# Sums of the last expert half interleaved otherwise, two output quarters weighted on GpSimd, and the meta tokens' load moved behind the first weight chunk

## The chip, the cores and the metric

The kernel runs on one core of a Trainium2 chip. The metric is the device time of one execution in microseconds (us). The time before is 867.6 us, the median of three runs (867.58 to 869.16).

## The reference, cut to what matters

16 learned meta tokens are put in front of 256 tokens of width 2048. One layer follows: a normalised projection into a recurrent group and an attention group, an output projection, and a mixture of 16 experts. The last step is a norm with weights, and only the 256 ordinary rows are given out.

```
h = concatenate([meta, x], axis=1)                       # 16 + 256 rows of 2048
proj = rmsnorm(h, norm1_g) @ w_in                        # first matrix: 2048 x 5120
h = h + concatenate([lru_out, att_out]) @ w_out
for e in range(16):                                      # experts, each 2048 -> 512 -> 2048
    he = silu(xt @ w_gate[e]) * (xt @ w_up[e])
    y = y + gate[:, e:e + 1] * (he @ w_down[e])
out = rmsnorm(h + y, final_norm_g)[:, 16:]               # y * rsqrt(mean(y*y) + eps) * g
```

## The kernel before

All engines run programs written out by hand, one stream each, with semaphores between them. An engine that waits holds up everything behind it in its stream. Nothing reorders the work.

**Opening.** SyncE's queue loads `x` in two pieces (columns 0 to 767, then the rest) into `h_res`, then the first 128 columns of `w_in` in two halves into `raw[0]`, then whole chunks of 1 MB into `raw[1]`, `raw[2]`. ScalarE's queue loads the small parameter rows and, second in its row, the 16 meta rows into `metan`. TensorE transposes `x` (`turn_x`, 16 pieces), the meta rows (16 transposes behind the sixth piece), and then starts the products of the first chunk. Each weight chunk is split by ScalarE into a rounded part `w_hi` and by VectorE into the rest `w_lo`; the activations likewise into `xt_hi` and `xt_lo`. Chunk 0 uses the 256 ordinary columns alone; chunk 1 is the first that needs the meta columns (`xt_lo_ready` at 17, and `hi_ready` at 2). VectorE waits for the transposed meta rows (`rows_turned` at 2) between the two halves of `w_lo[0]`.

**Middle.** 24 chunks for attention, 16 for the recurrence, 16 of `w_out`, routing, and then the experts, two transfers of weights of 1 MB ahead of each two matrix pieces. A transfer starts when TensorE has used the slot that it writes.

**Ending.** The last two experts are A (14) and B (15). B's down projection is made in two halves of the output columns. `half_down(f, b)` is piece f (of four) of half b: four matmuls of 512 columns. `sums_a(m)` and `sums_b(m)` multiply the result, split into `y_hi` and `y_lo`, by the 0/1 matrix `back` that puts each expert's rows back among the tokens; A has four quarters m, B too. In B the quarters are m = 0 and 1 (columns 0 to 1023 of token tiles 0 and 1, from half 0) and m = 2 and 3 (columns 1024 to 2047, from half 1). For each quarter VectorE adds the product times the gate to `h_res` (`add`, line 1409), one after the other. `last_rest(b)` is VectorE's `y_lo` of half b, which sums of that half wait for; ScalarE's `y_hi` of half b (line 965) is in front of it.

ScalarE then squares the four quarters of B in the order m = 0 to 3 (line 970), all of them behind both `y_hi` copies in its stream, and takes a root for each tile. VectorE inverts the root and writes `yout`: `whole(t, j)` is `h_res` times the inverted root times `fgain`, for tile t and column half j. Quarter (0, 0) alone is made in two steps: `h_res` times `fgain` on VectorE (line 1578) and times the inverted root on ScalarE (line 979). SyncE stores the four quarters, 512 KB each. Between the adds VectorE also makes a mean out of the first squares of a tile (line 1585), for which it waits on `y_sq`:

```
for m in range(4):
    if m == 1:
        ...
        last_rest(1)
    add(S, B, m, B, m % 2, m // 2, SUMS[B][m])
    if m > 0 and m < 3:
        t = m - 1
        eng.wait_ge(y_sq, t + 1)
        eng.tensor_scalar(...).then_inc(y_mean, 1)
```

Of the kernel before, what the change touches and what calls it, by code (L numbers as in the profile page):

```python
# [8 lines left out]
P = 128  # L9
D = 2048  # L10
KC = D // P
# [130 lines left out]
def build(nc, x, meta_tokens, norm1_g, w_in, conv_w, conv_b, gate_a_w, gate_a_b, gate_x_w, gate_x_b,  # L142
# [3 lines left out]
    with ExitStack() as ctx:  # L146
# [314 lines left out]
        def _(sp_e):  # L461
# [10 lines left out]
            for i in range(2):  # L472
                cs = slice(i * KC // 2, (i + 1) * KC // 2)
                eng.dma_start(raw[0][:, cs, :], qkv_src(0, 0)[:, cs, :]).then_inc(raw_in[0] if i else x_in[2], 16)
            load_qkv(0, 1)
            load_qkv(0, 2)
# [107 lines left out]

            eng.wait_ge(yout_ready, 1)
            store(0, 1)
            eng.wait_ge(scaled, 1)
            store(0, 0)
            eng.wait_ge(yout_ready, 2)
            store(1, 1)  # L590
            eng.wait_ge(yout_ready, 3)
            store(1, 0)
            eng.wait_ge(out_done, 16 * 2 * NT)

        @block.gpsimd
        def _(eng):
# [78 lines left out]
            looped(eng, step, 1, LB // 2 - 1, lru_pair, 6)  # L675


        @block.scalar
        def _(eng):
            for r, src in ((ROW_G1, norm1_g[0].rearrange("(c p) -> c p", p=P)),  # L680
# [7 lines left out]
                eng.dma_start(params[r:r + src.shape[0], :], src).then_inc(g_in if r == ROW_G1 else params_in, 16)  # L688
                if r == ROW_G1:
                    eng.dma_start(metan[:, :], meta_tokens).then_inc(meta_in, 16)  # L690

# [274 lines left out]
            for m in range(4):  # L966
# [5 lines left out]
                if i == 1:  # L972
# [3 lines left out]
                                   bias=stat[:, YMS + t:YMS + t + 1], scale=1.0 / D).then_inc(y_ms, 1)  # L976
            eng.wait_ge(y_rstd, 1)
            eng.wait_ge(by_gain, 1)
            eng.activation(yout[:, 0, 0:D // 2], yout[:, 0, 0:D // 2], ACT.Copy, scale=stat[:, YRS:YRS + 1]).then_inc(scaled, 1)

        @block.vector
        def _(eng):
# [591 lines left out]
            for m in range(4):  # L1574
                if m == 1:
                    eng.wait_ge(fgain_out, 4)
                    eng.wait_ge(S.added, 4 * B + 1)
                    eng.tensor_tensor(yout[:, 0, 0:D // 2], h_res[:, 0, 0:D // 2], fgain[:, 0:D // 2], ALU.mult)\
                       .then_inc(by_gain, 1)
                    last_rest(1)  # L1580
                add(S, B, m, B, m % 2, m // 2, SUMS[B][m])
                if m > 0 and m < 3:
                    t = m - 1
                    eng.wait_ge(y_sq, t + 1)
                    eng.tensor_scalar(stat[:, YMS + t:YMS + t + 1], stat[:, YSQ + 2 * t:YSQ + 2 * t + 1], 1.0 / D, EPS,
                                      ALU.mult, ALU.add).then_inc(y_mean, 1)
# [16 lines left out]
            whole(1, 1)  # L1603
            whole(1, 0)

        @block.tensor
        def _(eng):
# [27 lines left out]
            for c in range(X_FIRST):  # L1635
                turn_x(c)
            eng.wait_ge(meta_in, 16)
            for c in range(KC):
                ins = eng.transpose(ps[:, 7, c * NM:(c + 1) * NM], metan[:, c * P:(c + 1) * P], ident[0:NM, 0:NM])
            ins.then_inc(rows_turned, 1)  # L1640
            eng.wait_ge(cols_ready, 1)
# [4 lines left out]
            for c in range(TURNED, KC):  # L1646
                turn_x(c)
            eng.wait_ge(hi_first, 1)
            for c in range(KC // 2):
# [453 lines left out]
            def last_two():  # L2103
# [48 lines left out]
                half_down(1, 0)  # L2152
                sums_a(0)
                sums_a(1)
                sums_a(2)
                half_down(2, 0)
                half_down(3, 0).then_inc(y_half, 1)
                sums_a(3)
                half_down(0, 1)
                half_down(1, 1)  # L2160
                sums_b(0)
                half_down(2, 1)
                half_down(3, 1).then_inc(S.pair_used, FC)
                for m in range(1, 4):
                    sums_b(m)
# [47 lines left out]
```

## Time and profile before

| | us |
|---|---|
| median of three runs | 867.6 |
| the profiled execution, its own time | 868.27 |
| span of the profiled execution | 866.4 |
| TensorE busy | 832.3 (96%) |
| VectorE busy | 420.0 (48%) |
| ScalarE busy | 276.6 (32%) |
| GpSimd busy | 46.9 (5%) |
| moved by DMA | 266.42 MB, 307 GB/s over the span |

The span runs from the first to the last instruction that was profiled; 1.87 us of the execution's own time lie outside it. PE is TensorE's matmuls, PEld its weight loads, DVE is VectorE, ACT ScalarE, POOL GpSimd, SP SyncE; a q behind a name is the engine's sequencer, which issues DMAs. An engine's busy share is a mean over stages that have different limits, so the stretches at both ends have to be read by themselves.

### The profile page before, as it was taken

To read this page: it belongs to the slowest core of one execution; us is meant where nothing else is said; L and a number is where in the kernel's file an instruction comes from. 1 tells how busy PE (TensorE), PEld (TensorE's weight loads), DVE (VectorE), ACT (ScalarE), POOL (GpSimd) and SP (SyncE) were. 2 spreads that over 40 slices of the span, in tenths; PEclk is the share of its full clock that TensorE was granted. 3 is DMA by queue.
4 is the path that set the end of the run, shared out by engine and by line. 5 is a ranking of instruction groups with operands and counts; after the bars stand their busy time and mean duration, and the time that the engine had idled before them with its cause. 6 is when DMAs were issued, how large, how long until landed. Compare 5 with 4: busy or idle time off the path is not lost.

```text
span 866.4 us, 12396 instructions
## 1 busy us (share of the span) xinstructions
PE 832.3 (96%) x4968; PEld 547.9 (63%) x4968; DVE 420.0 (48%) x653; ACT 276.6 (32%) x438; POOL 46.9 (5%) x77
## 2 busy tenths in 40 slices
PE   8999999999999999999999999999999999898984
PEld 7999999999999988896443444434443344233331
DVE  5876666667888855647174222322233222312307
ACT  6644444436777643454110111101110111001113
POOL 2200000001322400000000000000000000000000
PEclk9999999999999999999999999999999999999997
DMA  9755555566565479669999999999999999999993
GB/s 251 166 149 144 143 145 146 145 179 178 163 194 158 144 282 341 243 245 394 416 365 419 421 422 419 422 421 422 421 422 421 421 421 421 422 420 421 422 415 137
DMA packets 128064, 266.42 MB, mean 307 GB/s; under 512 B 9634, under 2 KB 93699, under 8 KB 103939
## 3 DMA queue, kind: packets, MB, share of 16 engines
q1 hardware_dynamic: 127810, 265.63, 82.0%
q8 instruction: 31, 0.51, 0.2%
q10 hardware_dynamic: 210, 0.18, 0.1%
q14 instruction: 13, 0.11, 0.0%
HBM read 263.69 MB, written 2.10 MB: 307 GB/s over the span
## 4 chain that ended last, share of the span: by engine, by line
PE 79%; DMA 14%; DVE 3%; ACT 1%; issue 1%; SPq 0%; DVEq 0%; ACTq 0%
PE ps L1978 20%; PE ps L1995 10%; PE ps L1631 9%; PE ps L1626 9%; PE ps L1627 9%; PE ps L1830 7%; DMA w_late<-in_exp_w_up 6%; PE ps L2005 4%; PE ps L1838 3%; DMA w_slot<-in_exp_w_down 3%; DMA w_slot<-in_exp_w_up 3%; PE ps L1940 2%; DMA h_res<-in_x 1%; PE ps L1715 1%; PE ps L1693 1%; DMA raw<-in_w_in 1%
## 5 line engine op out<-in xcount | busy, mean ns | idle before, releaser
L1978 PE MATMUL ps<-w_slot,x_t 128*64 128x512 f32 x960 | 239.7, 600 | 5.6 <-DMA w_slot<-in_exp_w_up 4.9
L1626 PE MATMUL ps<-xt_hi,w_hi 128*128 128x272 f32 (+1 forms) x640 | 162.6, 290 | 1.6 <-ACT w_hi L713 1.6
L1627 PE MATMUL ps<-xt_lo,w_hi 128*128 128x272 f32 (+1 forms) x640 | 159.4, 285 | 0.0
L1978 PEld LDWEIGHTS ps<-w_slot,x_t 128*64 128x64 f32 x960 | 75.5, 136 | 125.8 <-issue 125.1
L987 DVE TENSOR_TENSOR w_lo<-raw,w_hi 128x2048 fp32r<-128x2048 f32 x55 | 125.5, 2285 | 32.3 <-ACT w_hi L695 32.1
L1409 DVE SCALAR_TENSOR_TENSOR h_res<-ps,gates,h_res 128x1024 f32<-128x1024 f32 x60 | 76.8, 1283 | 126.2 <-PE ps L2005 126.2
L695 ACT ACTIVATE w_hi<-raw 128x2048 fp32r<-128x2048 f32 x55 | 105.3, 1915 | 99.2 <-DMA raw<-in_w_in 59.1
L1626 PEld LDWEIGHTS ps<-xt_hi,w_hi 128*128 128x128 f32 x640 | 120.4, 188 | 4.7 <-issue 2.5
L1627 PEld LDWEIGHTS ps<-xt_lo,w_hi 128*128 128x128 f32 x640 | 120.5, 188 | 0.3
L1995 PE MATMUL ps<-w_slot,h_f 128*64 128x512 f32 x424 | 97.8, 606 | 7.8 <-DVE h_f L1441 7.5
L922 ACT ACTIVATE gu_sb<-ps,tok 128x512 f32<-128x512 f32 x16 | 11.0, 688 | 237.7 <-PE ps L1978 237.7
L1631 PE MATMUL ps<-xt_hi,w_lo 128*128 128x272 f32 (+1 forms) x640 | 85.3, 285 | 0.0
L1631 PEld LDWEIGHTS ps<-xt_hi,w_lo 128*128 128x128 f32 x640 | 81.0, 188 | 0.4 <-issue 0.4
L1995 PEld LDWEIGHTS ps<-w_slot,h_f 128*64 128x64 f32 x424 | 35.1, 138 | 59.5 <-issue 47.6
L1402 DVE TENSOR_TENSOR y_lo<-ps,y_hi 128x1024 fp32r<-128x1024 f32 x15 | 18.3, 1223 | 92.7 <-ACT y_hi L916 92.7
L1830 PE MATMUL ps<-w_hi,mix_hi 128*128 128x512 f32 (+1 forms) x144 | 50.8, 368 | 0.0
L1830 PE MATMUL ps<-w_hi,mix_lo 128*128 128x512 f32 (+1 forms) x144 | 50.5, 366 | 0.0
L916 ACT ACTIVATE y_hi<-ps 128x1024 fp32r<-128x1024 f32 x15 | 15.4, 1024 | 96.0 <-PE ps L1995 96.0
L2005 PEld LDWEIGHTS ps<-y_hi,back 64*128 64x128 f32 x120 | 11.2, 183 | 49.2 <-issue 23.5
L900 ACT ACTIVATE x_t<-ps,g2pc 128x256 f32<-128x256 f32 x64 | 25.6, 478 | 25.4 <-PE ps L1940 25.0
L1838 PE MATMUL ps<-w_lo,mix_hi 128*128 128x512 f32 (+1 forms) x144 | 32.7, 369 | 0.0
L1438 DVE SCALAR_TENSOR_TENSOR gu_t<-th,ps 128x256 f32<-128x256 f32 x16 | 6.8, 422 | 52.7 <-ACT th L924 52.7
(292 smaller groups left out, 879.9 us busy)
## 6 DMA issues: line engine op xcount, KB each, us to landing
w_slot<-in_exp_w_gate SPq DMA_DIRECT2D x62, 1024.0 KB, 18.0
w_slot<-in_exp_w_up SPq DMA_DIRECT2D x58, 1024.0 KB, 17.6
w_slot<-in_exp_w_down SPq DMA_DIRECT2D x53, 1024.0 KB, 19.1
raw<-in_w_in SPq DMA_DIRECT2D x39, 1024.0 KB, 5.8
raw<-in_w_out SPq DMA_DIRECT2D x16, 1024.0 KB, 5.1
w_late<-in_exp_w_up SPq DMA_DIRECT2D x6, 1024.0 KB, 17.7
w_late<-in_exp_w_down SPq DMA_DIRECT2D x4, 1024.0 KB, 22.8
w_slot<-in_exp_w_down SPq DMA_DIRECT2D x8, 512.0 KB, 21.2
```

Source lines behind the costliest of these rows:

```text
L695: eng.activation(w_hi[s][:, :, :], raw[s][:, :, :], ACT.Copy).then_inc(hi_ready, 1)
L900: eng.activation(x_row(g, kc), ps[:, (1, 7)[n % 2], j * QUAD * C:(j + 1) * QUAD * C].rearrange("p (u s) -> p u s", u=QUAD), ACT.Copy, scal ...
L987: eng.tensor_tensor(w_lo[s][:, :, :], raw[s][:, :, :], w_hi[s][:, :, :].bitcast(F32), ALU.subtract)\
L1409: return eng.scalar_tensor_tensor(out=h, in0=ps[:, bank:bank + 2, :], scalar=gates[:, t, ds(e, 1)], in1=h, op0=ALU.mult, op1=ALU.add).then ...
L1626: eng.matmul(o, w_hi[s][:, k, :], act_hi[:, k, t0:], start=(k == 0), stop=False, skip_group_check=True)
L1627: eng.matmul(o, w_hi[s][:, k, :], act_lo[:, k, t0:], start=False, stop=False, skip_group_check=True)
L1631: return eng.matmul(ps[:, acc, 0:act_hi.shape[2] - t0], w_lo[s][:, k, :], act_hi[:, k, t0:], start=False, stop=(k == KC - 1), skip_group_c ...
L1830: eng.matmul(o, mix[:, c, t * P:(t + 1) * P], w[:, cols], start=(j + cc + k == 0), stop=False, skip_group_check=True)
L1838: ins = eng.matmul(o, mix_hi[:, c, t * P:(t + 1) * P], w[:, cols], start=False, stop=(j == 3 and cc == 3), skip_group_check=True)
L1978: ins = eng.matmul(ps[side * C:(side + 1) * C, bank, :], x(2 * j + c), w_slot[slots[side]][:, half, c * F:(c + 1) * F], start=(j + c == 0) ...
L1995: ins = eng.matmul(ps[side * C:(side + 1) * C, banks[b], :], h_f[:, f, :], w_slot[slot][:, b, side * F:(side + 1) * F], start=(f == 0), st ...
L2005: ins = eng.matmul(ps[:, bank + side, :], back[rows, t * P:(t + 1) * P], y[rows, i, :], start=(y is y_hi), stop=(y is y_lo))
```

## The change

Four edits, in three places of the program.

1. The meta rows are loaded on SyncE's queue, behind both halves of `raw[0]` and ahead of `raw[1]`, and no longer on ScalarE's queue. TensorE's 16 transposes of them come behind all 16 pieces of `x`.
2. In B's last half and around it TensorE's order is another: `half_down(2, 0)` comes ahead of A's first three sums, `half_down(3, 0)` behind them, and `sums_b(1)` ahead of `half_down(3, 1)`.
3. VectorE makes the add of quarter 1 ahead of `last_rest(1)`.
4. The products of `h_res` and `fgain` for quarters (0, 0) and (1, 0) are made on GpSimd; ScalarE multiplies both by the inverted root. The stores go in the order (0, 1), (0, 0), (1, 1), (1, 0), as before, with the last one behind ScalarE.

```diff
@@ block.sync
                 eng.dma_start(raw[0][:, cs, :], qkv_src(0, 0)[:, cs, :]).then_inc(raw_in[0] if i else x_in[2], 16)
+            eng.dma_start(metan[:, :], meta_tokens).then_inc(meta_in, 16)
             load_qkv(0, 1)
...
-            eng.wait_ge(yout_ready, 1)
-            store(0, 1)
-            eng.wait_ge(scaled, 1)
-            store(0, 0)
-            eng.wait_ge(yout_ready, 2)
-            store(1, 1)
-            eng.wait_ge(yout_ready, 3)
-            store(1, 0)
+            for t in range(NT):
+                eng.wait_ge(yout_ready, t + 1)
+                store(t, 1)
+                eng.wait_ge(scaled, t + 1)
+                store(t, 0)
@@ block.gpsimd
+            eng.wait_ge(fgain_out, 4)
+            for t in range(NT):
+                eng.wait_ge(S.added, 4 * B + t + 1)
+                eng.tensor_tensor(yout[:, t, 0:D // 2], h_res[:, t, 0:D // 2], fgain[:, 0:D // 2], ALU.mult).then_inc(by_gain, 1)
@@ block.scalar
-                if r == ROW_G1:
-                    eng.dma_start(metan[:, :], meta_tokens).then_inc(meta_in, 16)
...
-            eng.wait_ge(y_rstd, 1)
-            eng.wait_ge(by_gain, 1)
-            eng.activation(yout[:, 0, 0:D // 2], yout[:, 0, 0:D // 2], ACT.Copy, scale=stat[:, YRS:YRS + 1]).then_inc(scaled, 1)
+            for t in range(NT):
+                eng.wait_ge(y_rstd, t + 1)
+                eng.wait_ge(by_gain, t + 1)
+                eng.activation(yout[:, t, 0:D // 2], yout[:, t, 0:D // 2], ACT.Copy, scale=stat[:, YRS + t:YRS + t + 1])\
+                   .then_inc(scaled, 1)
@@ block.vector
             for m in range(4):
-                if m == 1:
-                    eng.wait_ge(fgain_out, 4)
-                    eng.wait_ge(S.added, 4 * B + 1)
-                    eng.tensor_tensor(yout[:, 0, 0:D // 2], h_res[:, 0, 0:D // 2], fgain[:, 0:D // 2], ALU.mult)\
-                       .then_inc(by_gain, 1)
+                if m == 2:
                     last_rest(1)
...
             whole(1, 1)
-            whole(1, 0)
@@ block.tensor
             for c in range(X_FIRST):
                 turn_x(c)
-            eng.wait_ge(meta_in, 16)
-            for c in range(KC):
-                ins = eng.transpose(ps[:, 7, c * NM:(c + 1) * NM], metan[:, c * P:(c + 1) * P], ident[0:NM, 0:NM])
-            ins.then_inc(rows_turned, 1)
...
             for c in range(TURNED, KC):
                 turn_x(c)
+            eng.wait_ge(meta_in, 16)
+            for c in range(KC):
+                ins = eng.transpose(ps[:, 7, c * NM:(c + 1) * NM], metan[:, c * P:(c + 1) * P], ident[0:NM, 0:NM])
+            ins.then_inc(rows_turned, 1)
             eng.wait_ge(hi_first, 1)
...
                 half_down(0, 0)
                 half_down(1, 0)
-                sums_a(0)
-                sums_a(1)
-                sums_a(2)
                 half_down(2, 0)
+                for m in range(3):
+                    sums_a(m)
                 half_down(3, 0).then_inc(y_half, 1)
                 sums_a(3)
                 half_down(0, 1)
                 half_down(1, 1)
                 sums_b(0)
                 half_down(2, 1)
+                sums_b(1)
                 half_down(3, 1).then_inc(S.pair_used, FC)
-                for m in range(1, 4):
+                for m in range(2, 4):
                     sums_b(m)
```

How the instructions stand, TensorE at its start, before (the transposes of `x` and of the meta rows, and the first products):

```order
L1620 MATMUL ps<-ident,h_res 128x128 x12
L1639 MATMUL ps<-ident,metan 128x16 x16
L1620 MATMUL ps<-ident,h_res 128x128 x20
L1626 MATMUL ps<-xt_hi,w_hi_57 128x256
L1627 MATMUL ps<-xt_lo,w_hi_57 128x256
```

The same place after the change:

```order
L1617 MATMUL ps<-ident,h_res 128x128 x32
L1643 MATMUL ps<-ident,metan 128x16 x16
L1623 MATMUL ps<-xt_hi,w_hi_57 128x256
L1624 MATMUL ps<-xt_lo,w_hi_57 128x256
```

The meta transposes now stand directly ahead of the first product.

TensorE in the second half of B's down projection, before (slots 107 to 110 are pieces f = 0 to 3; `back_b` marks a sum of B, `y_hi` and `y_lo` with two sides each):

```order
L2130 MATMUL ps<-w_slot_107,h_f_159 64x512 x2
L2130 MATMUL ps<-w_slot_108,h_f_159 64x512 x2
L2005 MATMUL ps<-y_hi,back_b 128x512 x2
L2005 MATMUL ps<-y_lo,back_b 128x512 x2
L2130 MATMUL ps<-w_slot_109,h_f_159 64x512 x2
L2130 MATMUL ps<-w_slot_110,h_f_159 64x512 x2
L2005 MATMUL ps<-y_hi,back_b 128x512 x2
L2005 MATMUL ps<-y_lo,back_b 128x512 x2
```

The same place after the change:

```order
L2127 MATMUL ps<-w_slot_107,h_f_159 64x512 x2
L2127 MATMUL ps<-w_slot_108,h_f_159 64x512 x2
L2002 MATMUL ps<-y_hi,back_b 128x512 x2
L2002 MATMUL ps<-y_lo,back_b 128x512 x2
L2127 MATMUL ps<-w_slot_109,h_f_159 64x512 x2
L2002 MATMUL ps<-y_hi,back_b 128x512 x2
L2002 MATMUL ps<-y_lo,back_b 128x512 x2
L2127 MATMUL ps<-w_slot_110,h_f_159 64x512 x2
```

The second sum of B has moved ahead of the last piece, f = 3, of the last half.

VectorE from A's first three adds to B's last add, before (line 1409 is the add, 1567 `last_rest`, 1578 the product with the norm's weights, 1585 the mean, 1594 `whole`):

```order
L1409 SCALAR_TENSOR_TENSOR h_res<-ps,gates,h_res 128x1024 x3
L1567 TENSOR_TENSOR y_lo<-ps,y_hi 128x512
L1409 SCALAR_TENSOR_TENSOR h_res<-ps,gates,h_res 128x1024 x2
L1578 TENSOR_TENSOR yout<-h_res,fgain 128x1024
L1567 TENSOR_TENSOR y_lo<-ps,y_hi 128x512
L1409 SCALAR_TENSOR_TENSOR h_res<-ps,gates,h_res 128x1024
L1585 TENSOR_SCALAR stat<-stat 128x1
L1409 SCALAR_TENSOR_TENSOR h_res<-ps,gates,h_res 128x1024
L1585 TENSOR_SCALAR stat<-stat 128x1
L1409 SCALAR_TENSOR_TENSOR h_res<-ps,gates,h_res 128x1024
```

The same place after the change:

```order
L1411 SCALAR_TENSOR_TENSOR h_res<-ps,gates,h_res 128x1024 x3
L1569 TENSOR_TENSOR y_lo<-ps,y_hi 128x512
L1411 SCALAR_TENSOR_TENSOR h_res<-ps,gates,h_res 128x1024 x3
L1583 TENSOR_SCALAR stat<-stat 128x1
L1569 TENSOR_TENSOR y_lo<-ps,y_hi 128x512
L1411 SCALAR_TENSOR_TENSOR h_res<-ps,gates,h_res 128x1024
L1583 TENSOR_SCALAR stat<-stat 128x1
L1411 SCALAR_TENSOR_TENSOR h_res<-ps,gates,h_res 128x1024
```

The product with the norm's weights is gone from VectorE, the first mean, which waits for ScalarE's square of quarter 0, now stands ahead of the second `last_rest`.

## Rows read from the trace of the kernel before

**Rows 1.** The page: the chain that ended last, shares of the span by engine.

```profile
PE 79%; DMA 14%; DVE 3%; ACT 1%; issue 1%; SPq 0%; DVEq 0%; ACTq 0%
```

**Rows 2.** Busy time by stretch: PE, PEld, DVE, ACT, POOL, clock, DMA share, GB/s.

```profile
20.00:40.00 20.00, 20.00 (x162) 19.32 (x161) 16.57 (x27) 12.93 (x20) 5.48 (x2) 1.00 0.77 181
...
100.00:300.00 200.00, 199.09 (x1547) 191.39 (x1546) 148.12 (x229) 114.37 (x175) 32.86 (x44) 1.00 0.56 158
...
500.00:800.00 300.00, 288.11 (x1400) 117.77 (x1396) 82.37 (x96) 36.53 (x70) 0.00 (x0) 0.99 1.01 421
```

**Rows 3.** Instructions in order of time, opening: start, us, engine, line, idle before.

```profile
2.33 4.86 SPq L474 DMA_DIRECT2D raw<-in_w_in  x1
...
10.07 1.30 PE L1639 MATMUL ps<-ident,metan 16*128 16x16 f32 x16
...
11.58 2.37 PE L1620 MATMUL ps<-ident,h_res 128*128 128x128 f32 x20 [0.21 <-DMA h_res<-in_x]
...
15.54 0.39 PE L1626 MATMUL ps<-xt_hi,w_hi 128*128 128x256 f32 x1 [1.59 <-ACT w_hi L713]
```

**Rows 4.** The same issue (second half of `raw[0]`): KB, us from issue to landing.

```profile
raw<-in_w_in SPq DMA_DIRECT2D x1, 512.0 KB, 12.6
```

**Rows 5.** Two stretches of the opening, as in rows 2.

```profile
5.00:8.00 3.00, 2.39 (x10) 1.84 (x10) 0.17 (x1) 1.59 (x2) 2.15 (x11) 1.00 1.00 236
8.00:10.00 2.00, 2.00 (x11) 1.74 (x9) 0.51 (x2) 1.46 (x4) 0.00 (x0) 1.00 1.02 392
```

**Rows 6.** The load of piece (2, 0): its issue in time, its KB and us to landing.

```profile
820.87 2.12 SPq L579 DMA_DIRECT2D w_slot<-in_exp_w_down  x1
...
w_slot<-in_exp_w_down SPq DMA_DIRECT2D x1, 512.0 KB, 22.5
```

**Rows 7.** The chain that ended last, ending: start, us, what.

```profile
843.94 1.65 PE ps L2005 x12
845.59 1.87 PE ps L2130 x8
847.46 0.67 PE ps L2005 x4
```

**Rows 8.** Instructions of VectorE and ScalarE in order of time, ending.

```profile
844.71 3.67 DVE L1409 SCALAR_TENSOR_TENSOR h_res<-ps,gates,h_res 128x1024 f32<-128x1024 f32 x3 [0.83 <-PE ps L2005]
...
852.09 1.23 DVE L1578 TENSOR_TENSOR yout<-h_res,fgain 128x1024 f32<-128x1024 f32 x1
...
853.23 0.68 DVE L1567 TENSOR_TENSOR y_lo<-ps,y_hi 128x512 fp32r<-128x512 f32 x1
...
855.09 1.27 DVE L1409 SCALAR_TENSOR_TENSOR h_res<-ps,gates,h_res 128x1024 f32<-128x1024 f32 x1
...
858.17 1.28 DVE L1594 SCALAR_TENSOR_TENSOR yout<-h_res,stat,fgain 128x1024 f32<-128x1024 f32 x1
...
859.57 2.48 DVE L1594 SCALAR_TENSOR_TENSOR yout<-h_res,stat,fgain 128x1024 f32<-128x1024 f32 x2
...
852.57 0.60 ACT L965 ACTIVATE y_hi<-ps 128x512 fp32r<-128x512 f32 x1 [4.47 <-PE ps L2130]
...
854.01 0.19 ACT L970 ACTIVATION_READ_ACCUMULATOR sq_out<-h_res 128x1 f32 x1
...
859.14 1.13 ACT L979 ACTIVATE yout<-yout,stat 128x1024 f32<-128x1024 f32 x1
```

**Rows 9.** The stretch in which the four stores move, as in rows 2.

```profile
860.20:865.20 5.00, 0.00 (x0) 0.00 (x0) 1.85 (x2) 0.08 (x1) 0.00 (x0) 0.50 0.99 396
```

**Rows 10.** GpSimd's groups of instructions: xcount | busy us, mean ns of one.

```profile
L664 POOL TENSOR_TENSOR gl<-gl,yg_t 128x256 f32<-128x256 f32 x8 | 8.2, 1020 | 0.7
...
L624 POOL TENSOR_TENSOR bias<-bias,s_sb 128x416 f32<-128x416 f32 x1 | 1.1, 1062 | 0.1
```

**Rows 11.** A short idle of TensorE and its clock afterwards, as in rows 2.

```profile
756.00:757.00 1.00, 0.19 (x2) 0.00 (x0) 0.36 (x1) 0.38 (x1) 0.00 (x0) 1.00 0.98 410
...
758.00:759.00 1.00, 1.00 (x4) 0.25 (x2) 0.00 (x0) 0.00 (x0) 0.00 (x0) 0.50 0.98 410
```

## The prediction

> **What bounds the kernel now.** I read the page first, then the stretches, then both ends in order of time. The chain that ended last is TensorE for 79% and DMA for 14% [rows 1]. The stretches say which of the two holds where: TensorE is busy for all of 20 to 40 us and for 199.09 of the 200 us from 100 to 300, while from 500 to 800 us the transfers run without a gap (share 1.01, 421 GB/s) and TensorE idles for 12 us [rows 2]. The expert loads wait for slots and lists that TensorE's earlier work sets free. So a shift of the first product goes, nearly one for one, through the whole program, and I find no slack that swallows it. The ends have chains of their own.
>
> Opening: TensorE turns the meta rows at 10.07, in 1.30 us, and then still waits 0.21 us for the second piece of `x`, which lands just ahead of 11.58 [rows 3]. So the meta transposes cost nothing where they stand: they fill a wait. The first product starts at 15.54, released by ScalarE's first half of `w_hi`, after 1.59 us of idleness [rows 3]; that half is behind twelve pieces of `xt_hi`, six of which need the second piece of `x`. What bounds the opening is the landing of `x`.
>
> Ending: the sums wait for VectorE and it for them, the last store waits for the last `whole`. But the four stores of 0.52 MB move at 396 GB/s without a gap from 860.2 for 5 us [rows 9]. From the first store on the queue is the bound, not VectorE.
>
> **The change: the meta rows.** Moving them does two opposite things.
>
> It takes 0.13 MB out from in front of the rest of `x`. At 392 GB/s, the rate from 8 to 10 us, this alone is 0.33 us. But from 5 to 8 us, where the meta rows move, the rate is only 236 GB/s [rows 5]: 0.71 MB where 1.18 would have gone, so 0.47 MB is missing, or 1.2 us. How much of that hole the meta rows cause no row tells. Gain on `x` and on all behind it: 0.33 to 1.2 us; I take 0.8, as the hole lies just where they move.
>
> It puts the 16 transposes directly ahead of the first product, behind a landing that is now late. The second half of `raw[0]` is issued at 2.33 and blocks the issuer for 4.86 us [rows 3], so the meta issue comes at about 7.2; that is harmless, since the queue has work up to 2.33 + 12.6 = 14.93, when that half lands [rows 4]. The meta rows land behind it: 14.93 − 0.8 (gain) + their own time in the new place. That time is 0.33 at the full rate, 1.2 if they make the same hole again; I take 0.55, since the pieces behind are small and fill in: 14.7. Add 1.25 for the transposes (1.30 less what overlaps): the first product at 15.95 instead of 15.54, **+0.4**. Bounds: best, gain 1.2 and cost 0.33: 15.3, −0.25. Worst, gain 0.33 and cost 1.2: 15.8 + 1.25 = 17.05, +1.5. ScalarE's half is ready by 15.54 in every case and no longer binds. VectorE, queued on `rows_turned` between its two halves of `w_lo[0]`, is held for a few tenths; TensorE needs the second half 2.8 us after its first product, so this is covered. Chunk 1 has no less slack than before, as TensorE comes to it later. ScalarE's queue loses one issue of 0.4 us while it waits for `x` anyway: nothing.
>
> The Trainium skill (SBUF — State Buffer, "Door 1: The DMA port swizzle") has it that a transfer's speed depends on how many of 16 ports its partitions reach; partitions 0 to 15 reach 4, measured at 104 GB/s. By that the 0.13 MB take 1.26 us wherever they stand, and the low rate from 5 to 8 us agrees; the sum would be 14.93 − 1.2 + 1.26 + 1.25 = 16.24, +0.7.
>
> **The change: TensorE's order in the end.** One piece of `half_down` takes 0.94 (two in 1.87), one sum alone 0.67, three together 1.65 [rows 7]; from the start of a sum to VectorE's add 0.77 (843.94 to 844.71), an add 1.27, back to back 1.20 (three in 3.67) [rows 8]. Piece (2, 0) lands at 820.87 + 22.5 = 843.4 [rows 6], and now stands ahead of A's sums, which were ready to start at 843.94. It ends at 844.35, so A's sums and adds are 0.4 late: adds at 845.1, 846.3, 847.5, to 848.8. The rest of TensorE's row: sums to 845.95, piece (3, 0) to 846.9, sum A3 to 847.55, pieces (0, 1) and (1, 1) to 849.45, just when `last_rest(0)` (848.7 to 849.4) is done; sum B0 to 850.1, piece (2, 1) to 851.05, sum B1 to 851.7, piece (3, 1) to about 852.7. Before, ScalarE's `y_hi` behind that piece started at 852.57 [rows 8]; now at 852.75. Adds: A3 to 850.6, B0 to 851.8, B1 851.85 to 853.1, where before the gain's product (1.23) stood at 852.09.
>
> **The change: the wait on VectorE.** Now it matters what stands behind the add B1: the mean, which waits for ScalarE's square of B0, and behind it `last_rest(1)`. ScalarE makes that square only after `y_hi`. From the start of `y_hi` to the end of the accumulator's read are 1.63 us (852.57 to 854.20 [rows 8]), so the square is there at 852.75 + 1.63 = 854.4. VectorE idles from 853.1 to 854.4, although `y_hi` is ready at 853.35. Then the mean, 0.1, `last_rest(1)` to 855.15, the sum, and 0.77 later the add B2: at 856.0. Before it started at 855.09: **+0.9**. The product taken off VectorE is replaced by a longer wait. Without that wait B2 would start at 854.85, a gain of 0.25.
>
> From B2 the chain is unchanged: 3.08 us to `whole(0, 1)` (858.17), the first store at its end. That shift, 0.9, moves the first store and with it the 5 us of stores. The product of 1.28 us taken off the end of VectorE's row saves nothing: ScalarE's second scaling is done at 859.14 + 0.9 + 2 × 1.13 = 862.3, the third `whole` was done at 862.05, and the last store is queued behind three others in both cases.
>
> GpSimd's two products: between 1.06 us for 416 columns and 1.02 for 256 [rows 10], 1024 columns take 2.6 to 4.1. I take 2.8, the longer row's kind being nearer: done at 857.4, needed at 860.0. Hidden.
>
> **Sum:** 0.4 + 0.9 = +1.3 us on the profiled execution's 868.27, which gives 869.6. That execution lies 0.67 above the median of 867.6, so the median should be **868.9**.
>
> **The rivals.**
> - *The meta rows land late.* Everything as above, but they land at 15.8 (the worst bounds): +1.5 + 0.9 = +2.4, 870.0. For it: the hole from 5 to 8 us. Against: the hole costs `x` as much, and gives it back when it goes. It makes the change measurably slower from a landing at 15.1 on (0.9 + 0.85). Chance 0.24.
> - *TensorE's clock falls before B's last two sums.* TensorE now idles from 852.7 to 855.2, 2.5 us. A microsecond with 0.19 us of work, 756 to 757, was followed at 758 by the clock at half (0.50, 1.2 GHz) [rows 11]. The sum then takes up to 0.77 more: +0.4 to 0.8, about 869.5. Chance 0.12.
> - *GpSimd's products are slow and hold VectorE.* At 4.1 us each they end at 860.05, the second scaling after 861.2, harmless to the stores. If VectorE's `whole(0, 1)`, due at 859.1, has to wait for them, it costs 1.0: 869.9. Chance 0.06. The Trainium skill (SBUF — State Buffer, "shared port pair") says that a VectorE operation with two SBUF inputs and a GpSimd operation exclude each other for a whole instruction. The adds have one SBUF input, `whole` has two; by that rule only this overlap counts.
> - *Faster.* The hole was all the meta rows' doing (start −0.25 or, should they not queue behind the chunk, up to −1.2, where ScalarE binds again), and the square comes early enough (−0.25): 867.1 to 866.2. Against: the row of ScalarE is fixed. Chance 0.13.
> - The forecast, 868.9: chance 0.45; its own range 868.3 to 869.6.
>
> **How the numbers follow.** This kernel's measurement tells about 0.2%, or 1.7 us, from nothing: 865.9 to 869.3 is no change. The forecast lies inside, and the upper third of its range, most of the first three rivals and the spread of medians lie beyond: slower 0.38. Faster by 1.7 us needs more than all gains that I can find: 0.06. The rest, 0.56, is no change. The range of 8 in 10 takes the first rival and the small gain: 867.3 to 870.5.
>
> **What would show it.** In the changed trace: the second piece of `x` lands 0.33 to 1.2 us earlier; the meta rows at 14.1 to 15.8; the first product stands directly behind 16 meta transposes at about 15.95; TensorE idle 2.5 us ahead of B's third sum; VectorE idle about 1.3 us ahead of the mean (line 1583), released by ScalarE's line 970; the stores' stretch 5 us long again and 1.3 us later than before (0.4 of it from the opening, if that passes through whole). I am wrong if the meta rows don't hold the first product, if the mean starts right behind the add B1, or if a shift of the first product is swallowed in the middle.

## The result

The changed kernel takes **871.53 us**, median of 5 runs (870.98 to 871.91), against 867.6 (867.52 to 869.16) before in the same comparison: a ratio of 1.0041, interval 1.0028 to 1.0054. It is slower by more than a measurement of this kernel can hide, and lies above the predicted range. The profiled execution took 870.98 against 868.27, its span 869.2 against 866.4: +2.8. The medians are 3.9 apart, since the profiled execution of before lies 0.67 above its median and that of the change 0.55 below.

### The opening after the change

TensorE in order of time (start, us, engine, line; in brackets the idle time before and who ended it):

```profile
6.49 1.48 PE L1617 MATMUL ps<-ident,h_res 128*128 128x128 f32 x12
9.97 2.37 PE L1617 MATMUL ps<-ident,h_res 128*128 128x128 f32 x20 [2.01 <-DMA h_res<-in_x]
15.13 1.16 PE L1643 MATMUL ps<-ident,metan 16*128 16x16 f32 x16 [2.79 <-DMA metan<-in_meta_tokens]
16.22 0.38 PE L1623 MATMUL ps<-xt_hi,w_hi 128*128 128x256 f32 x1
16.44 0.28 PE L1624 MATMUL ps<-xt_lo,w_hi 128*128 128x256 f32 x1
...
17.30 0.41 PE L1623 MATMUL ps<-xt_hi,w_hi 128*128 128x256 f32 x1
...
20.68 0.28 PE L1623 MATMUL ps<-xt_hi,w_hi 128*128 128x256 f32 x1
```

These answer to the rows of TensorE in [rows 3]. The second piece of `x` is there by 9.97 and not by 11.58: **1.6 us earlier**. The meta rows hold the first product, as predicted, but until 15.13 plus 1.16: the first product stands at 16.22, 0.68 later than the 15.54 of before. TensorE has two idle stretches ahead of it, 2.01 and 2.79 us. And then one product takes 0.41 instead of 0.28, until the next row at 20.68. The stretches show why (busy times, clock, DMA share, GB/s, as in [rows 2]):

```profile
5.00:8.00 3.00, 2.96 (x19) 2.46 (x18) 0.17 (x1) 2.12 (x5) 2.15 (x11) 1.00 1.03 413
12.00:13.00 1.00, 0.34 (x4) 0.10 (x1) 1.00 (x3) 1.00 (x4) 0.00 (x0) 1.00 0.84 87
13.00:14.00 1.00, 0.00 (x0) 0.00 (x0) 1.00 (x4) 0.88 (x1) 0.00 (x0) 1.00 1.20 169
16.80:20.00 3.20, 3.20 (x17) 3.20 (x16) 3.20 (x7) 1.87 (x3) 0.00 (x0) 0.50 1.20 290
```

The last row matters most: from 16.8 to 20 us the granted clock is 0.50, 1.2 GHz, while TensorE is busy all the time. The same view of before, 16 to 20 us, has 1.00:

```profile
16.00:20.00 4.00, 4.00 (x37) 4.00 (x36) 4.00 (x8) 3.65 (x7) 0.00 (x0) 1.00 1.20 290
```

The rate of 236 GB/s from 5 to 8 us [rows 5] is 413 now, and the hole stands from 12 to 14 us (87 and 169 GB/s), where the meta rows now move.

How far the shift goes is seen where SyncE issues the load of the sixth chunk, which waits for TensorE's use of a buffer; first before, then after:

```profile
27.51 0.38 SPq L469 DMA_DIRECT2D raw<-in_w_in  x1
```

```profile
29.74 0.38 SPq L469 DMA_DIRECT2D raw<-in_w_in  x1
```

+2.23: the late first product is 0.68 of it. The other 1.55 arise while the clock is at half; E3 and E11 below test whether the clock makes them. At the other end, the chain of work gives the landing of piece (2, 0), start of the wait and its length:

```profile
821.92 23.07 DMA w_slot<-in_exp_w_down
```

844.99, where it was 843.4 [rows 6]: +1.6. The middle gave 0.6 of the 2.2 back in this execution.

### The ending after the change

VectorE, ScalarE, TensorE and GpSimd, the rows that answer to [rows 7] and [rows 8]:

```profile
846.81 3.67 DVE L1411 SCALAR_TENSOR_TENSOR h_res<-ps,gates,h_res 128x1024 f32<-128x1024 f32 x3 [1.34 <-PE ps L2002]
...
856.30 0.15 DVE L1583 TENSOR_SCALAR stat<-stat 128x1 f32<-128x1 f32 x1 [1.40 <-ACT sq_out L970]
856.37 0.68 DVE L1569 TENSOR_TENSOR y_lo<-ps,y_hi 128x512 fp32r<-128x512 f32 x1
857.88 1.28 DVE L1411 SCALAR_TENSOR_TENSOR h_res<-ps,gates,h_res 128x1024 f32<-128x1024 f32 x1 [0.83 <-PE ps L2002]
...
860.98 1.29 DVE L1592 SCALAR_TENSOR_TENSOR yout<-h_res,stat,fgain 128x1024 f32<-128x1024 f32 x1
```

```profile
854.63 0.60 ACT L965 ACTIVATE y_hi<-ps 128x512 fp32r<-128x512 f32 x1 [5.28 <-PE ps L2127]
855.13 1.05 ACT L970 ACTIVATE sq_out<-h_res 128x1024 f32<-128x1024 f32 x1
```

```profile
857.10 0.50 PE L2002 MATMUL ps<-y_hi,back_b 64*128 64x512 f32 x2 [2.52 <-DVE y_lo L1569]
```

```profile
853.61 4.70 POOL L678 TENSOR_TENSOR yout<-h_res,fgain 128x1024 f32<-128x1024 f32 x2 [550.26 <-DVE h_res L1411]
```

The mean (line 1583) waits 1.40 us for ScalarE's square, `last_rest(1)` is queued behind it, and TensorE idles 2.52 us for `last_rest(1)`. The add B2 starts 2.79 us later than before (857.88 for 855.09); less the 1.6 by which piece (2, 0) was late, the ending's own cost is **1.2 us**. `whole(0, 1)` is 2.81 late, so behind B2 nothing changed.

### The profile page after: what moved, and what is told of

Same layout as the page of the kernel before. It is cut to its first block, busy times and chain, and to the rows that moved or that the text cites. A ratio compares the mean times of both kernels' runs of the same rounds, so it can differ in the third digit from the quotient of the medians.

```text
span 869.2 us, 12398 instructions
## 1 busy us (share of the span) xinstructions
PE 832.1 (96%) x4968; PEld 548.2 (63%) x4968; DVE 417.9 (48%) x651; ACT 277.6 (32%) x439; POOL 49.4 (6%) x79
## 4 chain that ended last, share of the span: by engine, by line
PE 83%; DMA 11%; DVE 3%; ACT 1%; SPq 1%; issue 1%; ACTq 0%; DVEq 0%
PE ps L1975 21%; PE ps L1992 10%; PE ps L1628 9%; PE ps L1623 9%; PE ps L1624 9%; PE ps L1827 7%; DMA w_slot<-in_exp_w_up 7%; PE ps L2002 4%; PE ps L1835 3%; DMA w_slot<-in_exp_w_down 3%; PE ps L1937 2%; DMA metan<-in_meta_tokens 1%; PE ps L1712 1%; PE ps L1690 1%; DMA raw<-in_w_in 1%
## 5 line engine op out<-in xcount | busy, mean ns | idle before, releaser
L678 POOL TENSOR_TENSOR yout<-h_res,fgain 128x1024 f32<-128x1024 f32 x2 | 4.7, 2370 | 550.3 <-DVE h_res L1411 550.3
```

## The experiments

Each kernel is given as the edit to another. "Before" is measured beside it on the same chip each time. From the traces I take three marks that later or earlier stages don't disturb: the first product, the issue of the sixth chunk's load, and the time from the landing of B's piece (1, 0) to the start of the add B2 (the add of B's quarter m = 2). The last one is 12.98 us before and 14.17 after. `keep_running(n)` is the kernel's own helper that issues n matmuls of `ident` with itself, whose result nobody reads; in E3 and in E6 to E13 it stands where TensorE would wait in the opening (idle matmuls, in short).

### E1: the opening alone, E2: the ending alone

E1 is before with the meta rows' load behind `raw[0]` and the transposes behind all of `x`. E2 is before with the other three edits.

> The kernel before with the edits of the opening alone: the meta load on SyncE's queue behind the first weight chunk, its transposes directly ahead of the first product. My theory after the changed kernel's trace: the first product at 16.2 us instead of 15.5 (+0.7), TensorE's clock at half for about 3.4 us from 16.7 on (+1.5), so chunk loads from the sixth on 2.2 us late, of which the middle gives back some tenths: 2.0 to 2.7 us over the time before, 869.6 to 870.3. Rival (the middle swallows the shift, since the last expert weights landed only 0.8 to 1.6 us later in the changed kernel): 867.6 to 868.6.

> The kernel before with the edits of the ending alone (TensorE's order, VectorE's order, the products with the norm's weights on GpSimd), the opening as before. Theory (VectorE waits 1.4 us for ScalarE's square ahead of the second last_rest, and the first piece moved ahead of A's sums costs 0.4 to 0.5): the last add but one starts 1.2 us later after the last weight landing, 868.7 to 868.9. Rival (this part is worth a gain and the whole loss is the opening's): 867.3 or less.

E1: 871.42 us (869.86 to 872.82), before 868.58, ratio **1.0036** (1.0024 to 1.0048). E2: 870.04, ratio **1.0019** (1.0006 to 1.0032). By medians +2.84 and +1.46, together 4.3 where the whole change has 3.9. So most of the loss is the opening's. Both came out above what I had expected; before's own median was 1.0 higher here than in the first comparison, which is a part of it. In E1 the clock is at half again, from just ahead of the first product at 16.84:

```profile
16.30:19.60 3.30, 3.30 (x20) 3.26 (x19) 2.65 (x5) 2.24 (x5) 0.00 (x0) 0.50 1.19 290
```

In E2 the distance to B2 is 14.35, +1.37; its first product is at 15.55, as before, and its mean and its add B2 wait so:

```profile
854.46 0.15 DVE L1584 TENSOR_SCALAR stat<-stat 128x1 f32<-128x1 f32 x1 [1.39 <-ACT sq_out L971]
...
856.23 1.28 DVE L1412 SCALAR_TENSOR_TENSOR h_res<-ps,gates,h_res 128x1024 f32<-128x1024 f32 x1 [1.02 <-PE ps L2003]
```

### E3: the opening alone, TensorE kept running; E7: the same for before

```diff
@@ E3, on E1: block.tensor, between the first six pieces of x and the rest
+            keep_running(7)
             eng.wait_ge(x_in[1], 16)
...
+            keep_running(11)
             eng.wait_ge(meta_in, 16)
```

E7 is before with `keep_running(3)`, `(5)` and `(5)` ahead of the waits for the first piece of `x`, for the second, and for the first product.

> The opening alone, as in the run before, plus 18 idle matmuls of 128 columns on TensorE (7 ahead of its wait for the second piece of x, 11 ahead of its wait for the meta rows), which fill its two idle stretches and compute nothing that is used. Theory (1.5 of the opening's 2.2 us are the clock's fall after those two idle stretches): clock at full from the first product on, first product at 16.2 to 16.4, time 0.5 to 0.9 over before, 868.1 to 868.5. Rival (the clock's fall is accidental and costs nothing in the median; the late products or another cause make the 2.2): as the run without the matmuls, within 0.3.

> The kernel before, nothing changed but 13 idle matmuls (3, 5 and 5) in TensorE's three waits of the opening. Theory (a clock that falls after idle stretches at the start costs time in some executions of the kernel before too, which spread over 5 us while those of the opening with idle matmuls spread over 2): median 0.8 to 1.6 us under the kernel before and a spread under 2.5 us. Rival (the 0.8 that the opening with idle matmuls won comes from the meta rows' new place): same median as before.

E3: 867.79 (866.72 to 868.76), ratio **0.9986** (0.9974 to 0.9998), 3.6 us below E1 and 0.3 below the range that I gave. Its first product stands only 0.27 earlier than E1's:

```profile
15.48 1.16 PE L1647 MATMUL ps<-ident,metan 16*128 16x16 f32 x16 [0.54 <-DMA metan<-in_meta_tokens]
16.57 0.39 PE L1625 MATMUL ps<-xt_hi,w_hi 128*128 128x256 f32 x1
16.80 0.28 PE L1626 MATMUL ps<-xt_lo,w_hi 128*128 128x256 f32 x1
```

```profile
16.00:20.00 4.00, 4.00 (x40) 3.97 (x39) 3.32 (x7) 2.81 (x6) 0.00 (x0) 1.00 1.19 294
```

The clock stays at 1.00, and the sixth chunk's load is issued at 28.54: +1.03 for a first product 1.03 late, nothing more. E11 (below) does the same to the whole change: the first product at 16.13 for 16.22, the clock at 1.00 from 16 to 20 us, the sixth chunk's load at 28.14 for 29.74. So the extra 1.5 us up to that load are the clock's, shown by taking its fall away. The 3.6 us between the medians of E1 and E3 are more than that, and the rest needs another cause.

E7: 866.59 (865.91 to 867.49), before 868.73, ratio **0.998** (0.997 to 0.999). The kernel before gains too, 2.1 us, more than the 0.8 to 1.6 that I expected. Its own runs spread from 866.48 to 871.1 us, in two heaps at about 867.2 and 869.7; with the idle matmuls the spread is 1.6 us.

My theory was that before, too, pays for the clock in some executions. The traces don't bear it out. The table gives how much later each point is reached than in the trace of before, in us:

| | first product (15.54) | sixth chunk's load (27.51) | a load in the recurrence (204.92) | first store (859.49) |
|---|---|---|---|---|
| the change | +0.68 | +2.23 | +1.96 | +2.80 |
| E11, the change with idle matmuls | +0.59 | +0.63 | −0.29 | +0.60 |
| E1 | +1.30 | +2.59 | +2.63 | +2.92 |
| E3 | +1.03 | +1.03 | +0.11 | −0.80 |
| E7 | −0.20 | −0.17 | −1.10 | −1.83 |

Of the 1.83 us that E7's trace gains, 0.17 are there at the sixth chunk's load, and the trace of before had no fall of the clock in the opening. In E2, E4 and E5, which have before's opening, it did fall, ahead of the first product (to 0.50, from 12.6, 12.3 and 11.6 us on, for 3.4 us), and their sixth chunk's load came at 27.71, 27.53 and 27.48 for 27.51: 0.2 later at most.

The next 0.9 us come from one wait in the recurrence. A chunk's load lands about a microsecond later, ScalarE's `w_hi`, VectorE behind it and in the end TensorE wait for it. Before, then E7 (where TensorE doesn't wait):

```profile
194.73 1.91 ACT L695 ACTIVATE w_hi<-raw 128x2048 fp32r<-128x2048 f32 x1 [4.53 <-DMA raw<-in_w_in]
...
201.45 0.72 PE L1768 MATMUL ps<-xc,g_w 128*128 128x272 f32 x2 [0.91 <-DVE xc L1202]
```

```profile
193.63 1.92 ACT L695 ACTIVATE w_hi<-raw 128x2048 fp32r<-128x2048 f32 x1 [3.59 <-DMA raw<-in_w_in]
...
200.35 0.73 PE L1771 MATMUL ps<-xc,g_w 128*128 128x272 f32 x2
```

All six traces without the added idle matmuls have this wait (before 0.91, the change 0.65, E1 0.98, E2 0.73, E4 0.96, E5 0.28), none of the nine with them has it. From 188 to 195 us, the time of that load, the six also have one transfer of the kind "instruction", as here in before, and the nine have none:

```profile
q8 instruction: 1, 0.02, 1.3%
```

So idle matmuls do something besides keeping the clock up: the timing of the rest changes with them. That this transfer is what delays the chunk is not shown, nor where the last 0.7 us of E7 come from. What the idle matmuls give in the median can't be put down to the clock alone. E3 and E7 both have them and differ in the arrangement alone: 0.79 against 2.14 below before, 1.35 us, which is what the late first product is worth (1.23 in the traces, 16.57 against 15.34).

### E4: the ending alone, each mean one add later

```diff
-                if m > 0 and m < 3:
-                    t = m - 1
+                if m >= 2:
+                    t = m - 2
                     eng.wait_ge(y_sq, t + 1)
```

> The ending alone, but each mean is made one add later on VectorE, so that last_rest(1) no longer stands behind the wait for ScalarE's square. Theory (that wait is 1.2 us of the ending's loss): VectorE's idle of 1.4 us ahead of the mean is gone, last_rest(1) starts right behind y_hi, and the time is 1.1 to 1.3 under the ending alone, 867.4 to 867.8. Rival (the moved piece (2, 0) and the moved sum make most of the loss): at most 0.5 under the ending alone.

868.39 (867.71 to 870.25), ratio **1.0** (0.9988 to 1.0012): the 1.46 us of E2 are gone (1.65 between the two medians, for 1.1 to 1.3 expected). In the trace `last_rest(1)` waits 0.36 for `y_hi` and no longer 1.39 for the square, TensorE idles 1.42 instead of 2.52, and the distance to B2 is 13.08 for 14.35.

```profile
853.09 0.69 DVE L1570 TENSOR_TENSOR y_lo<-ps,y_hi 128x512 fp32r<-128x512 f32 x1 [0.36 <-ACT y_hi L966]
854.61 1.29 DVE L1412 SCALAR_TENSOR_TENSOR h_res<-ps,gates,h_res 128x1024 f32<-128x1024 f32 x1 [0.83 <-PE ps L2003]
```

It is the wait, then, and neither TensorE's order nor GpSimd that cost the time in the end. Both stand here as in the change and leave 0.1.

### E5: as E4, with piece (2, 0) back behind A's first three sums

```diff
-                half_down(2, 0)
                 for m in range(3):
                     sums_a(m)
+                half_down(2, 0)
```

> The ending with the late mean, and with piece (2, 0) put back behind A's first three sums, as before; what is left of the change there is the sum of quarter 1 ahead of the last piece and the products on GpSimd. Theory (piece (2, 0) ahead of A's sums costs 0.4 to 0.5 us on A's adds, but most of it is given back in VectorE's wait for the next piece): 0.1 to 0.3 us under the run with the late mean alone, last store 0.0 to 0.2 earlier after the last weights than in the kernel before. Rival (the 0.5 goes through to the end): 0.4 to 0.6 under it.

868.18, ratio **0.9996** (0.9984 to 1.0008), which can't be told from E4. But the distance to B2 is 13.42, 0.34 longer, so my expectation was wrong. A's adds come earlier and then wait in the middle, 0.53 and 0.39, for sums that TensorE reaches later:

```profile
850.30 1.28 DVE L1412 SCALAR_TENSOR_TENSOR h_res<-ps,gates,h_res 128x1024 f32<-128x1024 f32 x1 [0.53 <-PE ps L2003]
851.97 1.28 DVE L1412 SCALAR_TENSOR_TENSOR h_res<-ps,gates,h_res 128x1024 f32<-128x1024 f32 x1 [0.39 <-PE ps L2003]
```

The early piece isn't a loss of its own; my reading is that it pays for the sum B1 that was put ahead of piece (3, 1), which no run tests by itself.

### E6: the load moved, the transposes behind the first products

```diff
@@ block.tensor
+            keep_running(6)
             eng.wait_ge(hi_first, 1)
...
+            eng.wait_ge(meta_in, 16)
+            for c in range(KC):
+                ins = eng.transpose(ps[:, 7, c * NM:(c + 1) * NM], metan[:, c * P:(c + 1) * P], ident[0:NM, 0:NM])
+            ins.then_inc(rows_turned, 1)
@@ block.vector
             lo_half(0)
+            lo_half(1)
             eng.wait_ge(rows_turned, 2)
```

It is before with the meta rows' load behind `raw[0]`, as in the change. What stands at "..." are the first 8 pairs of products of chunk 0; 7 more idle matmuls stand ahead of the wait for the second piece of `x`, and before's ending is kept.

> The kernel before with the meta load on SyncE's queue behind the first chunk, but its transposes behind the first eight pairs of products (VectorE's work on them behind the second half of w_lo), and with 7 and 6 idle matmuls ahead of the waits for x and for the first w_hi. Theory (x lands 1.5 us earlier without the meta rows in front, and only the transposes' place held the first product): first product at about 14.0 instead of 15.5; chunk 1 starts when the second chunk, landing at 18.7, is rounded, at 20.6 to 20.8 instead of 21.2; time 0.4 to 0.6 below the idle-matmul version of the kernel before. Rival (the landing of x is bound by something else, or the clock falls anyway): no less than that version.

866.27 (865.52 to 867.38), ratio **0.9975** (0.9965 to 0.9985): the fastest of all. The early `x` can now be used, the first product stands at 13.84, 1.7 us ahead of before's, and the late meta rows fall into TensorE's work:

```profile
13.84 0.39 PE L1625 MATMUL ps<-xt_hi,w_hi 128*128 128x256 f32 x1 [0.25 <-ACT w_hi L712]
...
15.92 1.16 PE L1651 MATMUL ps<-ident,metan 16*128 16x16 f32 x16
17.01 1.21 PE L1630 MATMUL ps<-xt_hi,w_lo 128*128 128x256 f32 x8
```

Of these 1.7 us only 0.39 are left at the sixth chunk's load (27.12), since the transposes now take 1.1 us of TensorE's work (15.92 to 17.01) instead of filling a wait, and 0.3 in the median against E7's, for the 0.4 to 0.6 that I expected; so small a difference can't be told from nothing.

### E8, E11: the whole change, repaired; E9: E6 with E5's ending

E11 is the change with `keep_running(7)` and `(11)` as in E3. E8 has the later mean of E4 besides. E9 joins E6's opening and E5's ending.

> The whole change with two repairs: 7 and 11 idle matmuls in the opening's two waits, and each mean one add later on VectorE. Theory (the clock's fall and the mean's wait are the whole loss but for the late first product): 2.8 to 3.3 us under the changed kernel, at or 0.5 under the kernel before, and within 0.3 of the opening with idle matmuls. Rival (the parts don't add up, something else of the change costs): more than 1 us over the opening with idle matmuls.

> The opening with the meta transposes deferred behind the first products and 13 idle matmuls, together with the ending that keeps the late mean, the old place of piece (2, 0), the early sum of quarter 1 and the products on GpSimd. If the two ends are independent: the opening's gain of 2.5 us and the ending's of 0.1 to 0.5 us, 2.4 to 2.9 us under the kernel before, the fastest of all. Rival (the ending's parts gain nothing): within 0.2 of the deferred opening alone, or over it.

> The whole change, untouched but for 7 and 11 idle matmuls in the opening's two waits. Theory (the clock costs the changed kernel 1.5 us in every execution, and the mean's wait 1.3): 1.2 to 1.5 us over the version that has the late mean too, so 0 to 0.3 over the kernel before. Rival (the clock's part is larger or smaller in the median than in one trace): more than 0.7 beside that.

| | median (range) | before beside it | ratio (interval) | B2 after (1, 0) |
|---|---|---|---|---|
| E11 | 869.18 (867.92 to 870.35) | 868.25 | 1.001 (0.9998 to 1.0023) | 14.37 |
| E8 | 867.37 (866.6 to 868.74) | 868.73 | 0.9992 (0.9981 to 1.0003) | 13.08 |
| E9 | 867.06 (866.27 to 867.49) | 868.25 | 0.998 (0.9968 to 0.9992) | 13.44 |

Idle matmuls take the change from 1.0041 to 1.001, the later mean from there to 0.9992; E8 lies 4.2 under the change, for the 2.8 to 3.3 expected. Against before nothing measurable of the loss is left, but before has no idle matmuls. Against E7, measured beside it, E8 is still 0.78 slower, about what its first product is late (16.10 for 15.34). E11 is 0.93 over before, for the 0 to 0.3 expected, and 2.5 over E10, which is before's ending with idle matmuls. E9 was to be the best and is not: its ending is 0.45 longer than before's, the rival's case (1.2 us under before, for the 2.4 to 2.9 expected). None of the endings that I tried beats before's 12.98.

### E10: only the transposes moved, the load left where it was

> The kernel before with the meta load where it was and only its 16 transposes moved directly ahead of the first product, with 12 idle matmuls (3 and 9) ahead of the two waits for x. Theory (it is the late landing, not the place of the transposes, that holds the first product; rows landed early are turned in the idle stretch of 1.6 us): first product at 15.4 to 15.6, time within 0.3 of the kernel before with idle matmuls, 2.0 under before. Rival (transposes ahead of the first product cost their own 1.2 us): 1 us over that.

Before with the 16 transposes directly ahead of the first product, and 3 and 9 idle matmuls: 866.66 (865.81 to 867.72), ratio **0.998** (0.9968 to 0.9993), the same as E7. The meta rows were long there, the transposes ran at 13.61, in a wait, and the first product at 15.27, a little earlier than expected. The transposes' place costs nothing; the landing does.

### E12, E13: what do 16 partitions cost on the queue?

```diff
@@ on E6, block.sync
             eng.dma_start(metan[:, :], meta_tokens).then_inc(meta_in, 16)
@@ E12
+            eng.dma_start(junk_m[:, :], meta_tokens).then_inc(more_in, 16)
@@ E13
+            eng.dma_start(lr1[:, 0:D // 8], meta_tokens.rearrange("m (a b) -> (m a) b", a=8)).then_inc(more_in, 16)
```

> E6's kernel with one transfer more: the 16 meta rows are loaded a second time, into an unused area of 16 partitions, directly behind the first load and ahead of `raw[1]`. It measures the price of such a load by itself, as the difference in the landing of `raw[1]` from E6 (18.51, with the second half of `raw[0]` at 14.31 and `raw[2]` at 22.20). Theory, 16 partitions are slow wherever they stand: `raw[1]` and `raw[2]` both 1.2 to 1.8 us later, at 19.7 to 20.3 and 23.4 to 24.0. Rival, the price that the prediction took, 0.55 (or 0.33, the bytes alone): `raw[1]` at 18.8 to 19.1. Whatever the run's own time does is no evidence.

> As the run with the meta rows loaded twice, but the second load spreads the same 128 KB over 128 partitions, 1 KB each, instead of 16 partitions with 8 KB each. Theory, the partitions make the price: `raw[1]` only 0.3 to 0.5 us later than in E6, at 18.8 to 19.0, and less than a second load into 16 partitions costs. Rival, any small transfer between two large ones makes a hole: the same delay as with 16 partitions, 1.2 us or more.

The issue of `raw[1]` and its us to landing in E6, E12, E13:

```profile
9.57 0.43 SPq L469 DMA_DIRECT2D raw<-in_w_in  x1
raw<-in_w_in SPq DMA_DIRECT2D x1, 1024.0 KB, 8.9
```

```profile
10.05 0.42 SPq L469 DMA_DIRECT2D raw<-in_w_in  x1
raw<-in_w_in SPq DMA_DIRECT2D x1, 1024.0 KB, 10.1
```

```profile
9.94 0.43 SPq L469 DMA_DIRECT2D raw<-in_w_in  x1
raw<-in_w_in SPq DMA_DIRECT2D x1, 1024.0 KB, 8.7
```

Landings at 18.5, 20.2 and 18.6. The same 128 KB cost `raw[1]` **1.7 us** into 16 partitions and **0.1** into 128, less than the 0.3 to 0.5 that I expected. `raw[2]` behind it landed at 22.2, 23.6 and 22.7: 1.4 and 0.5 later. The rate from 12 to 15 us, in E12 and in E13:

```profile
12.00:15.00 3.00, 2.75 (x24) 2.56 (x23) 3.00 (x6) 1.80 (x4) 0.00 (x0) 1.00 1.07 105
```

```profile
12.00:15.00 3.00, 2.75 (x24) 2.56 (x23) 2.95 (x6) 2.47 (x5) 0.00 (x0) 1.00 1.06 188
```

In E6 it was 183. The rival is out: a small transfer between large ones makes no such hole by itself. The DMA engines were busy alike in both (1.07 and 1.06), but in E12 they moved little more than half as much. E12 and E13 differ in the partitions, but also in the length of a piece (8 KB and 1 KB a partition) and in the tile that is written; the partitions are the likeliest cause, and the runs don't separate the three. Each is one execution. In the seven traces with one load of the meta rows behind `raw[0]`, `raw[1]` landed between 18.2 and 18.8; E13's 18.6 lies inside, E12's 20.2 far outside. E12's second half of `raw[0]`, issued ahead of both, also landed later, at 15.5 for 14.3.

## Why the prediction was wrong

The sum said +1.3, the medians say +3.9 and the traces +2.8, which are +2.2 up to the sixth chunk's load, −0.6 in the middle and +1.2 in the ending. By its steps:

- **Gain on `x`: too small.** 0.8 was taken, 0.33 to 1.2 were the bounds; it is 1.6 (1.3 in E1), outside them. The hole from 5 to 8 us went with the meta rows (413 GB/s for 236), and there was some more to gain. The bound of 1.2 counted only what was missing in that window.
- **Their own time in the new place: too small.** 0.55 was taken. The meta rows landed at 15.1 (6.22 + 8.9). The prediction let them move behind the second half of `raw[0]`; in fact they held that half up as well, which landed at 14.4 where 14.93 − 1.6 = 13.3 was to be expected from `x`. From 13.3 on, both together cost 1.8, and E12 has 1.7. The two errors nearly cancel, by luck: 15.1 where 14.7 stood, inside the bounds 14.1 to 15.8. The Trainium skill (SBUF — State Buffer, "Door 1: The DMA port swizzle") has DMA bandwidth depend on how many of the 16 ports the partitions reach, with 104 GB/s measured for partitions 0 to 15; the estimate from it was 1.26. E12 and E13 agree that the load into 16 partitions is costly and the one into 128 is not; the measured price is 1.7. I let the rows' lower bound outweigh it.
- **The first product: +0.68 for +0.4**, the sum of both, inside its bounds.
- **That its shift is all that the opening costs: this is the step that failed.** I wrote the clock as a rival of the ending, where TensorE idles 2.5 us, from a row at 756 to 759 us. In the opening the changed order makes two such idle stretches, 2.01 and 2.79, with only transposes between them and dense work, and I never asked the same question there. The clock's fall cost 1.55 us in the trace. With idle matmuls (E11) the clock stays up and the sixth chunk's load comes 0.63 late instead of 2.23. Before's own clock at 16 to 20 us was full in the profiled execution.
- **Shift passes one for one through the middle: half right.** It did through the opening's chunks (E3: 1.03 and 1.03), and about 0.6 of 2.2 was lost in the rest: 0.27 in the recurrence, where the change waits 0.65 and before 0.91, and 0.4 between there and the landing of piece (2, 0).
- **The ending's mechanism: right in each link** (adds of A late, `y_hi`, the square, the mean's wait of 1.3 now 1.40, then `last_rest(1)`; E4 takes the wait away and the loss with it). **Its size was 0.9 and is 1.2 to 1.4.** `y_hi` was to come 0.18 later than before and comes, less the 1.6, about 0.5 later (854.63 for 852.57); the add stands 0.78 behind its sum's start as priced where the clock is full, 0.96 in E2, where it fell.
- **TensorE's clock in the ending, chance 0.12:** in the profiled execution it fell only at 859.8, too late to matter; in E2 it fell at 855.6 and cost some 0.2.
- **GpSimd:** 2.37 us a product against 2.8, done at 858.3, hidden. VectorE's adds beside it took 1.28, as ever. The product taken off VectorE gained nothing: before, it ended about when `y_hi` was ready.
- **The stores:** still the bound behind the first one. Four of 512 KB end 6.5 us after the first is issued, as before, so the first store's shift is the end's shift.

**Open:** what makes the chunk's load near 190 us late in the traces without the added idle matmuls, and what makes before's two heaps. Both the change (0.65 us) and before (0.91) have the wait for it, so it is not what the prediction missed.

## What to carry to other kernels

Whenever an edit opens idle time on TensorE ahead of dense work, price the work behind it at half clock too; a few matmuls whose result nobody reads, put ahead of the wait, kept the clock up and saved the change 1.5 us up to the sixth chunk. Give the old kernel the same idle matmuls before you compare: it gained 2.1 us by them, mostly elsewhere and for a reason that isn't clear. A load into few partitions holds up the queue in both places where it was tried: place what needs it behind other work (E6), not the load behind other loads. In a stream in order, a cheap instruction with a wait (here a mean over one column) must stand behind whatever others are waiting for.

## What the runs showed of the hardware

- 16 partitions of 8 KB on the queue: 1.6 to 1.8 us for 0.13 MB, in two places and by itself (E12), against 0.1 to 0.5 for the same bytes over 128 partitions (E13). Such a load delays also a transfer issued ahead of it (by 1.2 us in E12).
- After idle stretches of 2.0 and 2.8 us, with transposes between and behind them, the clock was at 1.2 GHz for 3.4 us of nearly full work; with idle matmuls in those stretches it stayed at 2.4 GHz (E3, E8, E11).
- With before's opening the clock fell in three of four traces without idle matmuls, ahead of the first product, and cost 0.2 us at most. The two heaps of before's times, 2.5 us apart, are one with idle matmuls in the opening; the traces put most of that gain behind the opening, and its cause is open.
